# Where the two memory value blocks stand at the end of the trunk of a hybrid encoder layer

## The edit

Of the list, only its end differs. Both value blocks move: in place of the places before the first `out` block and behind `norm1`, they stand behind `norm1` and between the second scores and the first transposed probabilities. The places of the splits move with the blocks. The queue's first two loads of expert weights change places, as the blocks that they wait for do.

```diff
 ORDER = numbered("""
...
-    dfo split split gd dft memT split dfo dfnorm split kx hdT split split split kx split split bd
-    split split bd split vx split split out split split out norm1 split split vx x1T split split
-    split qx qx split xas xas xat split xas xao split xat xas xao xat xao xat xao wo norm2 wo x2T
-    norm2 logits x2T logits route
+    dfo split split gd dft memT split dfo dfnorm split kx hdT split split split kx split split bd
+    split split bd split out split split out norm1 split split vx x1T split split qx split split
+    split qx xas xas split vx xat split xas xao split xat xas xao xat xao xat xao wo norm2 wo x2T
+    norm2 logits x2T logits route
 """)
...
+            block_done(sp, BLOCKS.index(("qx", 1)))
+            load_block(1, 8, 2)
             block_done(sp, BLOCKS.index(("vx", 1)))
             load_block(1, 6, 0)
-            block_done(sp, BLOCKS.index(("qx", 1)))
-            load_block(1, 8, 2)
```

More of the change, by code:

```diff
@@ L89, in numbered @@
     return out
[L92 to L97, removed]
-    dfo split split gd dft memT split dfo dfnorm split kx hdT split split split kx split split bd
-    split split bd split vx split split out split split out norm1 split split vx x1T split split
-    split qx qx split xas xas xat split xas xao split xat xas xao xat xao xat xao wo norm2 wo x2T
-    norm2 logits x2T logits route
-""")
+ORDER = numbered("""normx split split vectors xT split split qm split split lambda gates km gates2 split split vm mls split split vm mls split split om mlo mls mlo split split om mls mlo split split qd mlo split split qd mlnorm split split kd hmT split split kd dfs split split dfa vd dft dfs dfa dfo split split vd dft dfs split dfo split dfa gm dft dfs dfa dfo split split gm dft split dfs dfo dfa bm split dft dfs dfa dfo split split bm dft dfs dfa dfo normmem split split gd dft dfs dfa dfo split split gd dft memT split dfo dfnorm split kx hdT split split split kx split split bd split split bd split out split split out norm1 split split vx x1T split split qx split split split qx xas xas split vx xat split xas xao split xat xas xao xat xao xat xao wo norm2 wo x2T norm2 logits x2T logits route""")
 def tiles_of(step):
```

## The computation

```python
def cross_attention(h, memn, wq, wkv, wo):
    B, S, _ = h.shape
    M = memn.shape[1]                                             # 256 memory tokens
    q = (h @ wq).reshape(B, S, X_HEADS, X_DH) * (X_DH ** -0.5)    # 4 heads of 256
    kv = memn @ wkv
    k = kv[..., :D_MODEL].reshape(B, M, X_HEADS, X_DH)
    v = kv[..., D_MODEL:].reshape(B, M, X_HEADS, X_DH)
    p = jax.nn.softmax(jnp.einsum('bshd,bmhd->bhsm', q, k).astype(jnp.float32), axis=-1)
    o = jnp.einsum('bhsm,bmhd->bshd', p.astype(v.dtype), v).reshape(B, S, D_MODEL)
    return o @ wo
...
        x = x + hybrid_mixer(rmsnorm(x, norm_mix[l]), ...)        # ends in  ... @ w_out
        x = x + cross_attention(rmsnorm(x, norm_xattn[l]), rmsnorm(mem, norm_mem[l]),
                                wq_x[l], wkv_x[l], wo_x[l])
        x = x + moe(rmsnorm(x, norm_ffn[l]), w_router[l], b_router[l], w_gu[l], b_gu[l],
                    w_dn[l], b_dn[l])
```

## The kernel as it stood

| what | value |
|---|---|
| time, median of 3 runs | 1441.23 us |
| profiled execution, its own time | 1436.47 us |
| its span | 1434.7 us |
| TensorE matmul (PE) busy | 1388.2 us, 97% |
| TensorE weight load (PEld) busy | 807.7 us, 56% |
| VectorE (DVE) busy | 419.2 us, 29% |
| ScalarE (ACT) busy | 337.9 us, 24% |
| GpSimd (POOL) busy | 33.5 us, 2% |
| PE's share of the chain that ended last | 92% |

### Profiler output for the unedited kernel

How to read it: one execution, slowest core, us unless ns; L and a number is a source line. 1 busy time by engine, 2 the same in 40 slices (tenths; PEclk the granted TensorE clock), 3 DMA queues, 4 the chain that set the end, 5 groups by cost and what they waited for, 6 DMA issues and landing times.

```text
span 1434.7 us, 18510 instructions
## 1 busy us (share of the span) xinstructions
PE 1388.2 (97%) x7752; PEld 807.7 (56%) x7752; DVE 419.2 (29%) x769; ACT 337.9 (24%) x521; POOL 33.5 (2%) x59
## 2 busy tenths in 40 slices
PE   8899999999969999999999999999999999999996
PEld 7799899998947444444444444444444444444442
DVE  5744665656353111121111111121111111111112
ACT  4565475844441100011000100011000100011001
POOL 1000000000140000000000000000000000000000
PEclk9899999999989899999999999999999999999998
DMA  8244444456555699999999999999999999999950
GB/s 273 81 155 176 153 141 174 150 177 219 192 202 220 278 419 421 426 428 427 429 428 426 429 428 427 428 428 428 428 427 427 429 425 428 428 427 430 427 251 32
DMA packets 62895, 470.65 MB, mean 328 GB/s; under 512 B 6375, under 2 KB 6592, under 8 KB 38240
## 3 DMA queue, kind: packets, MB, share of 16 engines
q1 hardware_dynamic: 61550, 469.52, 79.5%
q0 software_dynamic: 96, 0.39, 0.1%
q10 hardware_dynamic: 1202, 0.08, 0.1%
HBM read 468.93 MB, written 1.05 MB: 328 GB/s over the span
## 4 chain that ended last, share of the span: by engine, by line
PE 92%; DVE 4%; ACT 2%; issue 1%; DMA 0%; SPq 0%; ACTq 0%; DVEq 0%
PE bank L1373 31%; PE bank L1141 22%; PE bank L1404 16%; PE bank L1336 9%; PE bank L1414 4%; PE bank L1382 4%; PE bank L1395 2%; PE bank L1180 1%; PE bank L1387 1%; ACT halves L532 1%; DVE halves L747 1%; PE bank L1123 1%; DMA b_r<-in_b_router 0%; DVE stat L1002 0%; PE bank L1328 0%
## 5 line engine op out<-in xcount | busy, mean ns | idle before, releaser
L1373 PE MATMUL bank<-ring,mat 128*64 128x512 f32 x2048 | 454.8, 597 | 0.0
L1373 PEld LDWEIGHTS bank<-ring,mat 128*64 128x64 f32 x2048 | 144.8, 138 | 301.3 <-issue 301.3
L1141 PE MATMUL bank<-hi,halves 128*128 128x256 f32 x1280 | 234.5, 284 | 2.6 <-DVE lo L771 1.7
L1404 PE MATMUL bank<-ring,work_t 128*64 128x512 f32 x1024 | 226.8, 595 | 0.0
L1141 PEld LDWEIGHTS bank<-hi,halves 128*128 128x128 f32 x1280 | 200.9, 192 | 3.6 <-DVE lo L771 2.3
L696 ACT ACTIVATE work<-work 128x512 f32<-128x512 f32 x32 | 20.2, 630 | 732.1 <-DVE work L1055 732.1
L1141 PE MATMUL bank<-lo,halves 128*128 128x256 f32 x640 | 181.0, 283 | 0.0
L1055 DVE TENSOR_SCALAR work<-bank 128x512 f32<-128x512 f32 x32 | 22.1, 691 | 436.4 <-PE bank L1382 436.4
L1336 PEld LDWEIGHTS bank<-mat,mat 128*128 128x128 f32 x1056 | 132.3, 197 | 26.4 <-issue 26.4
L1404 PEld LDWEIGHTS bank<-ring,work_t 128*64 128x64 f32 x1024 | 70.7, 137 | 130.1 <-issue 127.9
L747 DVE TENSOR_TENSOR halves<-ring,halves 128x2048 fp32r<-128x2048 f32 x56 | 126.3, 2289 | 57.9 <-ACT halves L532 57.9
(11 more groups left out here) (227 smaller groups left out, 788.9 us busy)
## 6 DMA issues: line engine op xcount, KB each, us to landing
ring<-in_w_gu SPq DMA_DIRECT2D x128, 2048.0 KB, 10.2
ring<-in_w_dn SPq DMA_DIRECT2D x64, 2048.0 KB, 11.6
ring<-in_w_in SPq DMA_DIRECT2D x16, 2048.0 KB, 7.8
ring<-in_wkv_x SPq DMA_DIRECT2D x4, 2048.0 KB, 8.7
ring<-in_w_branch_m SPq DMA_DIRECT2D x2, 2048.0 KB, 7.9
ring<-in_w_branch_d SPq DMA_DIRECT2D x2, 2048.0 KB, 8.5
ring<-in_w_out SPq DMA_DIRECT2D x2, 2048.0 KB, 7.8
ring<-in_wq_x SPq DMA_DIRECT2D x2, 2048.0 KB, 8.9
```

The source lines that it names most:

```text
L1141: last = pe.matmul(out, still(a, kk), moving(b, kk), start=kk + a + b == 0, stop=kk == KC - 1 and a == 1)
L1373: last = pe.matmul(dst[half * CAP:(half + 1) * CAP, :], xg[:, 2 * j + k, :], ring[:, slots[j], c:c + HALF], start=j + k == 0, stop=False)
L1404: last = pe.matmul(tbank[half * CAP:(half + 1) * CAP, :], work_t[:, c * P + h * CAP:c * P + (h + 1) * CAP], ring[:, slots[4 + h], c * D + ...
```

## Expected

TensorE was taken to set the time. From 1441.2 us, 4.1 us for earlier transposes and 0.5 us for heads ready ahead were subtracted, giving 1436.6 us, in 8 of 10 cases within 1432.0 to 1440.5.

## On the chip

New time over old: 1.0057, so slower.

The kernel after takes 1448.42 us, the median of 8 runs (1444.92 to 1451.03), against 1440.84 us for the kernel before (median of 8, 1435.79 to 1441.63). The ratio is 1.0057 with a 95% interval of 1.0040 to 1.0074: slower by 7.6 us, where 4.2 to 4.6 us less had been forecast.

What follows compares the result with a forecast made beforehand.

Steps and rivals of the forecast that it cites:

- The query blocks were to start 11.73 us earlier: Trunk's end: one value block moves from ahead of the query blocks into the later hole, so they end at 382.44 us.
- Sizes: Cross-attention: value block 23.46 / 2 = 11.73 us, scores 2.01 us, and a 6.3 us hole before the first transposes.
- The split ahead of the copies: Between query blocks and scores: first `wo` half's split on ScalarE precedes the copies; 2.88 us where 0.73 us passed before.
- The value block hides the softmax: Between scores and first transposes: a value block fills TensorE's 6.3 us wait for the first head's softmax; transposes 4.1 us earlier.
- The stretch from the transposes to `wo`: Behind the first transposes: 26.24 us stays about as long; heads 0 and 1 ready ahead may give another 0.5 us.
- its strongest way to slower: Before `wo`: GpSimd's halves and clearing, without a gap, hold VectorE 9 us more, giving 1446 us; chance of slower overall 0.08.
- What changes at the trunk's end reaches the end of the launch nearly whole: From trunk to launch end: TensorE is nearly always busy among the experts, so the trunk's saving arrives whole.

Runs made afterwards that it cites:

- the norm bare: Against the kernel after: first value block put back between the last branch block and the first `out` block, the second left behind the scores; 1446.84 us, ratio to before 1.0034.

## Looking back

### Why the prediction was wrong

**The query blocks were to start 11.73 us earlier, as one value block left its place before the mixer's output projection: this step failed, and it is nearly the whole miss.** The step put the wait that the block had covered in that place at nothing. PE finishes the last branch block at 324.6 us, and the mix of the two branches, a chain through ScalarE and VectorE, is ready at 334.4 us in both kernels. Before the change PE spent that time in a value block, from 324.5 to 335.4 us; after it PE waits 9.8 us and comes back at half clock, which costs 2.3 us more. So the query blocks start 1.28 us later. At the start of `wo` the two traces lie 8.8 us apart, where 4.6 us the other way had been forecast; of these 13.4 us, 13.0 stand already in the start of the query blocks. **This uncovered wait is the main cause of the loss.** With the output projection made to wait for nothing (another operand, new order) the kernel took 1437.41 us against 1448.42 us; with the same edit in the old order it took 1440.67 us, no change. The wait left no line in the profile before: a wait that is covered shows nowhere among the waits.

**Sizes.** A value block was put at 23.46 / 2 = 11.73 us; it takes 10.93 us, in 48 matmuls of 512 columns where a query block has 96 of 256. And it starts behind both heads' scores (3.72 us), not behind the 2.01 us that the sum had. The 6.3 us in which TensorE was said to have nothing before the first transposes hold the second head's scores, and it waited for only 4.6 us of them. Without the wait for the mix this would still have been a gain by the medians: 1437.41 us, 3.6 us under the 1441.0 us that 30 runs of the kernel before took beside it, where 4.6 us had been forecast. The one trace of that kernel does not show the gain: `wo` starts at 432.08 us, against 429.45 before. There the last branch block ended 1.4 us later, and the scores took 6.50 us at a lower clock.

**The split ahead of the copies: right.** Scores start 3.0 us behind the query blocks (forecast 2.9). With that half one step later it was 0.7 us.

**The value block hides the softmax: right.** The 4.6 us wait at the first transposes is gone.

**The stretch from the transposes to `wo`: about right.** It was expected about as long with some 0.5 us gained, and takes 25.16 us for 26.24. Its parts changed though. VectorE's two scalings of the probabilities (L997), 0.61 us when nothing disturbs them, took 7.85 us while GpSimd worked on two halves in a row. The two timelines of the kernel after, VectorE's and GpSimd's, end within 0.2 us of each other (425.33 and 425.18):

```profile
406.12 0.61 DVE L997 TENSOR_SCALAR work<-work,stat 128x256 f32<-128x256 f32 x2
...
417.48 7.85 DVE L997 TENSOR_SCALAR work<-work,stat 128x256 f32<-128x256 f32 x2
```

In this the prediction saw its strongest way to slower: GpSimd holds VectorE for two halves (9 us) more, 1446 us. VectorE was indeed held up, but in the kernel before it had been so for 3.46 and 4.98 us in two pieces, so nothing is added. That the time came out near 1446 us is chance; the reason is another. The Trainium skill, "SBUF — State Buffer", section "SBUF: two separate sides", says that VectorE and GpSimd share a pair of ports: a GpSimd instruction, or one of VectorE's in a two-port mode, holds the pair for its whole length if it starts first, and the other waits. The end of the 7.85 us, 0.15 us behind that of the GpSimd pair, agrees; no run here took the GpSimd work away.

**What changes at the trunk's end reaches the end of the launch nearly whole: right, with the sign turned.** `wo` starts 8.81 us later, the second expert 7.84 us later, and the span is 8.5 us longer; the medians differ by 7.6 us.

### What to carry to other kernels

Before a block of matmuls is moved into a hole, ask what it hides where it stands: follow the operand of the instruction behind it to the time at which it is ready, and compare that with the end of the work in front of the block. Here there are three waits and two blocks: one for the mix (9.8 us, with 2.3 us of clock), one for the norm (5.1 us when bare) and one for the softmax (4.6 us). Leaving the last one bare was the cheapest of the three: 1440.8 us, against 1446.8 us with the norm bare and 1448.4 us with the mix bare (the intervals of these last two overlap). And a split of weights that stands in an engine's list ahead of the work for which PE waits lengthens the hole, and costs nothing where the hole is covered. One half put behind the copies took the wait before the scores from 3.0 to 0.7 us; the other, put behind the mix, took that wait from 9.8 to 7.2 us. Together they brought the new order to 1441.5 us, level with the old one; 2.9 us of this gain of 6.9 us are found in no trace.

### What the runs showed of the hardware

A short wait was followed by a low clock in some executions and not in others. The scores' 16 matmuls, started after the same wait of 3.0 us, took 3.72 us in the kernel after, and 6.50 and 6.69 us in the kernels without the mix wait and with the norm bare. Over 380 to 400 us the granted clock was 1.00 in the first and 0.83 and 0.89 in the two others. What decides between the two stays open. The same kernel before varies from 1435.1 to 1442.4 us over 30 runs; so a difference of a few us between two single traces says little, and the stretches of each had to be compared one by one.
